# Moving a transposition behind the third weight chunk, loading six ring chunks singly, and gathering in place of keep-busy products

**Profiler page.** The page is one execution under the profiler, slowest core; times in us unless marked ns, Lnnn a source line. Parts: engine busy times, 40 slices in busy tenths (PEclk is TensorE's granted clock), DMA queues, the critical chain, the costliest instruction groups (busy, mean ns, idle before and its releaser), DMA issues.

```text
span 422.6 us, 7127 instructions
## 1 busy us (share of the span) xinstructions
PE 392.2 (93%) x2826; PEld 263.9 (62%) x2826; DVE 200.6 (47%) x392; ACT 141.8 (34%) x257; POOL 20.1 (5%) x39
## 2 busy tenths in 40 slices
PE   6999999999999999999989999999999779679792
PEld 5998988677777777878765545453546335135251
DVE  3847574999888595673362323231222203112113
ACT  6734352638555535341430303030303012011014
POOL 3010000200000000000510000000000000000002
PEclk9999999999999999999999999999999989899898
DMA  8999999534352485569987999999999999999962
GB/s 295 421 406 352 399 382 395 198 136 158 106 186 99 152 347 200 205 243 365 420 359 268 433 425 426 410 424 426 426 428 428 426 426 430 426 428 426 430 267 99
DMA packets 16440, 140.29 MB, mean 332 GB/s; under 512 B 2081, under 2 KB 2465, under 8 KB 5025
## 3 DMA queue, kind: packets, MB, share of 16 engines
q1 hardware_dynamic: 15264, 138.07, 81.1%
q10 hardware_dynamic: 1152, 1.88, 1.2%
HBM read 138.90 MB, written 1.05 MB: 331 GB/s over the span
## 4 chain that ended last, share of the span: by engine, by line
PE 73%; DMA 18%; DVE 6%; issue 1%; POOL 0%; ACT 0%; POOLq 0%; DVEq 0%; SPq 0%
DMA ring<-in_experts 17%; PE bank L1758 10%; PE bank L1719 5%; PE bank L1785 5%; PE bank L1795 5%; PE bank L1525 5%; PE bank L1526 4%; PE bank L1527 4%; PE bank L1383 4%; PE bank L1384 4%; PE bank L1385 4%; PE bank L1646 2%; PE bank L1368 2%; PE bank L1647 2%; PE bank L1648 2%; PE bank L1487 1%
## 5 line engine op out<-in xcount | busy, mean ns | idle before, releaser
L1758 PE MATMUL bank<-ring,kv 128*32 128x512 f32 x512 | 65.9, 630 | 12.9 <-DMA ring<-in_experts 12.8
L458 DVE TENSOR_TENSOR part<-ring,part 128x2048 fp32r<-128x2048 f32 (+1 forms) x26 | 57.4, 2213 | 18.7 <-ACT part L451 18.6
L451 ACT CAST part<-ring 128x2048 fp32r<-128x2048 f32 (+1 forms) x26 | 48.0, 1847 | 32.5 <-DMA ring<-in_front 32.5
L1323 DVE TENSOR_TENSOR h<-h,bank 128x256 f32<-128x256 f32 x64 | 26.9, 421 | 60.6 <-PE bank L1795 60.3
L1719 PEld LDWEIGHTS bank<-qcur,att 128*128 128x128 f32 x256 | 31.6, 191 | 24.2 <-issue 24.2
L1758 PEld LDWEIGHTS bank<-ring,kv 128*32 128x32 f32 x512 | 13.7, 112 | 42.1 <-issue 29.7
L1525 PE MATMUL bank<-part,xhi 128*128 128x512 f32 x96 | 39.2, 408 | 0.0
L894 ACT ACTIVATE cw<-bank 128x256 f32<-128x256 f32 x8 | 3.1, 384 | 105.4 <-PE bank L1758 105.4
L1719 PE MATMUL bank<-qcur,att 128*128 128x128 f32 x256 | 38.4, 288 | 0.0
L1527 PE MATMUL bank<-part,xlo 128*128 128x512 f32 x96 | 37.5, 391 | 0.0
L1526 PE MATMUL bank<-part,xhi 128*128 128x512 f32 x96 | 37.5, 391 | 0.0
(11 more groups left out here) (250 smaller groups left out, 549.9 us busy)
## 6 DMA issues: line engine op xcount, KB each, us to landing
ring<-in_experts SPq DMA_DIRECT2D x35, 2048.0 KB, 27.6
ring<-in_front SPq DMA_DIRECT2D x28, 1024.0 KB, 5.6
ring<-in_experts SPq DMA_DIRECT2D x26, 1024.0 KB, 8.7
ring<-in_front SPq DMA_DIRECT2D x4, 512.0 KB, 6.9
ring<-in_projs SPq DMA_DIRECT2D x4, 512.0 KB, 5.0
ring<-in_front SPq DMA_DIRECT2D x2, 560.0 KB, 8.7
h<-in_x SPq DMA_DIRECT2D x2, 512.0 KB, 3.8
con<-in_vecs ACTq DMA_DIRECT2D x2, 512.0 KB, 7.5
```

The lines of the kernel that those rows point to most:

```text
L451: nc.scalar.copy(high(n, half)[:, 0:c].bitcast(F32R), raw(n, half)[:, 0:c]).then_inc(hi_done, 1)
L458: nc.vector.tensor_tensor(low(n, half)[:, 0:c].bitcast(F32R), raw(n, half)[:, 0:c], high(n, half)[:, 0:c], ALU.subtract).then_inc(split_do ...
L1758: ins = mm(bank[0][CAP * e:CAP * (e + 1)], xgT[:, q, CAP * e:CAP * (e + 1)], expert(j, q, e), start=(q == 0), stop=(q == NQ1 - 1))
```

**Old kernel.**

- time, median of 3 (range): 423.47 us (423.26 to 424.98)
- profiled execution: 424.43 us, span 422.6 us
- TensorE matmul busy: 392.2 us, 93%
- VectorE, ScalarE busy: 200.6 us, 141.8 us
- DMA moved: 140.29 MB, 332 GB/s over the span
- chain that ended last: TensorE 73%, DMA 18%, VectorE 6%
- waits of the first products (L1758) for weights: 12.8 us in 5
- waits of the second products (L1785) for weights: 2.8 us in 3

**Reference program.**

```
for e in range(N_EXPERTS):                       # 32
    h = silu(xt @ w1[e]) * (xt @ w3[e])          # 1024 -> 256
    out = out + combine[:, e:e + 1] * (h @ w2[e])  # 256 -> 1024
```

**Modification.** The turning of the weighted one-hot, with its waits, moves from the head of a block to behind its third chunk. Of the loads that refill the ring, the first six chunks are loaded one by one, each as soon as its own slot is free, where pairs were loaded; a semaphore counts three of them. In a round's last block the keep-busy products go, and the four gathers that stood behind the hidden layer and between the second products stand behind the fifth to eighth chunk.

```diff
+SINGLES = 6
...
+        single_in = sem("single_in")
...
-            for c in range(SLOTS, NC - 2, 2):
+            for c in range(SLOTS, SLOTS + SINGLES):
+                sp.wait_ge(expert_used, earlier(c) + 1)
+                sp.dma_start(ring[:, AT[c]], single(c)).then_inc(expert_in[AT[c] // 2] if c % 2 else single_in, 16)
+            for c in range(SLOTS + SINGLES, NC - 2, 2):
                 sp.wait_ge(expert_used, earlier(c + 1) + 1)
                 sp.dma_start(slots_of(c), experts[c // NQ, c % NQ // 2]).then_inc(expert_in[AT[c] // 2], 16)
...
+                if SLOTS <= c < SLOTS + SINGLES and c % 2 == 0:
+                    pe.wait_ge(single_in, 16 * (SINGLES // 2))
...
-                    pe.wait_ge(sel_done, b + 1)
-                    pe.wait_ge(hT_done, b + 1)
-                    for t in range(NT):
-                        ins = nc.tensor.transpose(bank[1][:, t * P:(t + 1) * P], flat(selw[:, t]), ident)
-                    ins.then_inc(cmb_full, 1)
-
-
                     pe.wait_ge(hn_done, b + 1)
                     for q in range(NQ1):
...
-                        if j == ROUND - 1 and 4 <= q < NQ1 - 1:
-                            pe.wait_ge(add_done, b * (NT * NQT) + 5)
-                            keep_busy(2, ident, con[:, K_TRI:K_TRI + 2 * P])
-
-                    pe.wait_ge(sel_step, b + 2)
-                    gather(0, 1)
+                        if q == 2:
+                            pe.wait_ge(sel_done, b + 1)
+                            pe.wait_ge(hT_done, b + 1)
+                            for t in range(NT):
+                                ins = nc.tensor.transpose(bank[1][:, t * P:(t + 1) * P], flat(selw[:, t]), ident)
+                            ins.then_inc(cmb_full, 1)
+                        if j == ROUND - 1 and q >= 4:
+                            pe.wait_ge(sel_step, b + 2)
+                            gather(q - 4)
+
+                    if j < ROUND - 1:
+                        pe.wait_ge(sel_step, b + 2)
+                        gather(0, 1)
...
-                    gather(2)
+                    if j < ROUND - 1:
+                        gather(2)
...
-                    gather(3)
+                    if j < ROUND - 1:
+                        gather(3)
```

**Forecast.** The expert weight stream and the matmul work left after its last pieces land were taken to set the end; 3.2 + 1.9 = 5.1 us off 423.5 gave 418.4 us, with 417.2 to 420.4 expected eight times in ten.

**After the run.** Run time stayed within half a per cent, down by 0.44%.

The changed kernel takes 422.52 us (median of ten runs), the kernel before 424.53 us in the ten runs beside it: ratio 0.9956, 95% interval 0.9946 to 0.9967, so 2.0 us faster. The profiled execution has a span of 420.4 us, where the one before had 422.6.

What follows compares the result with a forecast made beforehand.

Steps and rivals of the forecast that it cites:

- the second term: Last block: useless products take 4.3 us; gathers, next weights' landing and clock take some back, leaving 1.9 us saved.
- the first: Start of the experts' weight stream: first refill issued 3.4 us earlier, of which 3.2 us is kept at the end.
- The start: First refill of the ring goes out after one chunk, at 220.7 in place of 224.12 us, 3.4 us earlier.
- a stream that starts earlier ends earlier by as much: Expert weight stream, near its top rate from first release to about 408.5 us: an earlier start carries through to its end.
- The pace of the releases: Ring at the experts' start: each further chunk released every 2.0 to 2.5 us, about the time 1 MB takes.
- The way to the slow side: Last block: TensorE stays at half clock, some 9 us more matmul against 5 saved, about 427 us; slower given 0.03.

**Why the prediction was wrong.**

The forecast was 418.4 us: 5.1 us off a base of 423.5, from two terms, 3.2 us by a weight stream that starts earlier and 1.9 us by a shorter last block. The change took 2.0 us off (424.53 to 422.52 us, ratio 0.9956). The direction was right, and the second term came out at 1.6 us; the first failed. A further 1.1 us of the distance between 418.4 and 422.52 us is the base, which was the median of three runs and came out at 424.53 us in ten.

**The start moved as forecast.** The first refill of the ring went out at 220.54 us in place of 224.12, 3.6 us earlier, where 3.4 was forecast.

**The step that failed: "a stream that starts earlier ends earlier by as much".** It took for granted that the stream, once started, runs at its full rate to its end and never runs dry at a slot that is still in use. It does run dry. In a round of 48 chunks over 22 slots, chunks 40 to 43 (counted from 0) are put in slots 4 to 7, which chunks 26 to 29 hold, and TensorE reads those only in the third block. SyncE issues in order, so nothing goes out between 248.79 and 268.07 us. The kernel before had the same gap up to 268.47 us, but its stream began at about 225 us and had work queued until about 270; the one whose first refill went out 3.6 us earlier ran dry. Its rate fell to 131 and 49 GB/s in two microseconds, and between 264 and 280 us it moved 0.75 MB less than the kernel before, worth 1.8 us. Of a lead of 2.6 us at 234 us, 0.6 us was left when the fifth chunk of the last block landed (394.80 for 395.38 us), and the three kernels with the late start differ by 0.4 us there among themselves (394.98 to 395.38).

**This gap is the main cause of the missing 3 us, and that was shown by removing it.** With chunks 40 to 43 sent to slots 18 to 21 and chunks 44 to 47 to slots 8 to 11, and all else as in the change, the load that had gone out at 268.07 us went out at 251.67, no microsecond from 262 to 276 fell under 350 GB/s, and the kernel took 420.06 us, 0.9894 of the kernel before (0.9872 to 0.9915). Against the 0.9956 of the change that is another 0.0062 x 424.5 = 2.6 us; the spans of the two profiled executions differ by 1.9 us (418.5 for 420.4), about the 1.8 us that the dip was worth. In that trace both forecast terms are nearly there: the wait for the fifth chunk ended 2.3 us earlier than in the kernel before (393.07 for 395.38 us), and 14.7 us followed to the last second product in place of 16.5, together 4.1 of the 5.1 us. The same slots in the kernel before were worth nothing that can be measured (424.22 us, 0.9989, interval 0.9973 to 1.0005): the gap cost little while the stream was late.

The Trainium skill bears on how the wait turns into lost bytes: "DMA: Bandwidth & Descriptors", section "Anatomy of one DMA — SWDGE (gpsimd) path", says that DMA engines do not wait on semaphores, the issuing sequencer does, before it dispatches, and that a transfer, measured there as issued from GpSimd, has a fixed cost of about 2.0 us. The trace agrees with the first: SyncE's load goes out at 268.07 us, when TensorE has read the slot's chunk, and the rate falls to 131 and 49 GB/s meanwhile. Of the second it shows, for a load issued from SyncE, a part before the bytes: after the issue at 268.07 the rate was still 49 GB/s up to 269, and 279 in the next microsecond.

**The smaller loss in that term.** Already at 234 us the lead was 2.6 us and not the 3.2 that the forecast kept. In the two microseconds from 227 the stream moved 246 and 352 GB/s; against 427 that is 0.26 MB, 0.6 us. All three kernels that load the first chunks singly show such a drop (246 to 270, then 311 to 352 GB/s), and the three that load pairs moved 393 GB/s or more there. Whether the form of the loads makes it or their earlier time, no run here separates, and its cause stays open. The pace of the releases that the forecast gave, one every 2.0 to 2.5 us, did not hold either: the six single loads went out 2.1, 2.1, 1.4, 0.9 and 0.9 us apart.

**The last block's term held in size, by another split than forecast.** It was to save 1.9 us: the useless products take 4.3 us, and the clock and the landing of the next weights were to take part of it back. In the changed kernel the landing alone did; that the clock took nothing there was not foreseen, and the size came out near partly by luck. From the end of the wait to the last second product it took 14.9 us in place of 16.5, so 1.6 us. With the gathers moved alone the kernel took 422.80 us (0.9965, interval 0.9950 to 0.9979), most of the whole gain; with the early start alone it took 423.67 us (0.9980, 0.9964 to 0.9997). What takes back the rest in the changed kernel is the landing: TensorE waits 1.55 us for the seventh chunk and 0.85 us for the second products' weights. The wait for the pair of chunks of the first two second products ends at 404.70 us, at 404.87 with the gathers alone, at 402.80 with the other slots, and in each of the three the last second product begins 4.99 us later. So the end follows the landing, and an earlier landing counts in full.

**The way to the slow side did not come.** The forecast named one way to a slower kernel: without the useless products TensorE would stay at its lower clock through the last block. In the changed kernel the granted clock was 1.00 from 395 to 398 us and in the windows after it up to 410; with the gathers alone it was 0.50 from 395 to 398, 0.96 in the next 3 us and 1.00 after. There TensorE did not wait for the seventh chunk at all, and it still came early enough to wait 0.84 us for the weights of the second products, so the lower clock cost nothing at the end (14.9 us in both).

**What to carry to other kernels.**

When a stream of loads through a ring is started earlier, follow every later load to the reader that frees its slot: with loads issued in order, the first slot whose reader has not come yet stops all that stand behind it, and a stretch at full rate before the change does not show that there is no gap in the issues, as what is queued can cover one. Choose the slots for a round's last loads by when their readers are done, and see that the next round's loads into those slots still come in time. Once the work behind the last weights is cut below their landing, the landing sets the end, and only the stream can bring more.

**What was not expected of the hardware.**

TensorE's clock in the last block went with the place of the turned weights, but why is not shown. In the three kernels that turn them at the block's head the wait before the fifth chunk lasted 2.89 to 2.98 us, and from 395 to 398 us, behind it, the granted clock was 0.70 in the kernel before, 0.74 in that kernel with the other slots and 0.50 with the gathers alone, where 0.50 is the lower of the two levels, 1.2 of 2.4 GHz. In the three that turn them behind the third chunk, that wait lasted 2.38 to 2.43 us and the eight products behind it took 1.06 or 1.07 us, the time they have at full clock. With the single loads and the moved turning alone, where keep-busy products still ran, the tail was 15.7 us in that trace where 16.5 was expected.

The length of the wait does not tell which it will be. Two waits for weights in earlier blocks of the second round, the first in the changed kernel, the second with the single loads and the moved turning alone (L1759 is the first product in both):

```profile
336.05 3.44 PE L1759 MATMUL bank<-ring,kv 128*32 128x512 f32 x16 [2.48 <-DMA ring<-in_experts]
...
340.79 1.92 PE L1759 MATMUL bank<-ring,kv 128*32 128x512 f32 x16 [2.89 <-DMA ring<-in_experts]
```

After a wait of 2.48 us the granted clock was 0.50 from 336 to 339 us, and the sixteen products took 3.44 us; after one of 2.89 us it was 1.00 from 340 to 343 us, and they took 1.92 us. Each trace is one execution of its kernel, so the clock may fall at another wait in the next.
